# Quarter products for tile 0's expert rows, a third key buffer, and last rows taken singly

## The chip, the cores and the metric

The kernel runs on one core of a Trainium2 chip. The metric is device time in microseconds (us), the median of several executions; lower is better. Before the change it is 1051.12 us (3 runs, 1049.81 to 1052.68).

The engines are PE (TensorE, matrix products; PEld is its weight load), DVE (VectorE), ACT (ScalarE), POOL (GpSimd) and SP (which issues DMAs here). Each runs its own program, and they wait for one another on semaphores. All DMA queues share 16 DMA engines.

## The reference

One layer of a decoder for 256 prompt tokens and 8 sample tokens, with width 1024, in float32: a joint input projection; native sparse attention and block-sparse attention over paged caches of 1024 past positions; a gated merge and an output projection; layer norm; then a retrieval of experts (PEER) and a second layer norm. The part of the reference that matters most here is the retrieval:

```python
sv, si = lax.top_k(s, PEER_TOPK)                 # 8 heads, 2 x 128 keys, best 16 of each
fs, fpos = lax.top_k(cand, PEER_TOPK)            # best 16 of the 256 pairs
eidx = jnp.take_along_axis(cidx, fpos, axis=-1)  # of 16384 experts
g = jax.nn.softmax(fs, axis=-1)
act = gelu(einsum('nd,nhkd->nhk', xb, u_tab[eidx]))
return einsum('nhk,nhkd->nd', (g * act), v_tab[eidx])
```

Each token takes 8 x 16 = 128 experts, each with a row of u and a row of v, 1024 numbers each.

## The kernel before, in words

Tokens are worked on in three tiles: tile 0 and tile 1 are 128 prompt tokens each, one to a partition, and tile 2 is the 8 sample tokens.

*Attention with the past keys.* After the input projection PE runs through 16 steps (4 head pairs times 4 kinds) of prompt attention. Between the steps it takes one of 16 key chunks of the sample tokens (`decode_scores`, L1141 and L1144): 8 samples times 2 halves, 4 pages of 320 KB each. A chunk lies in one of two sets of the tile `pages` (the back of `ring`); chunk c uses set c % 2. SP loads pages 0 and 1 of a chunk and POOL pages 2 and 3 (`load_chunk`, L438 and L439), in loops whose page numbers are read from a table through registers; before each load the queue waits for `kv_used` of the set, which PE raises when it is done with the chunk there. Behind the last chunk in POOL's queue stand the load of the window values `win_v` (L609) and then the value pages (`load_values`, L458), which use the same space as the keys and wait for the last two chunks. On SP the merge weights 2 to 4 are loaded behind chunk 1, then come the key loop and the value pages, and between these the other merge weights (`merge_gate`, L1056).

*Expert rows.* For tile 0, then tile 1, POOL issues one gather for each of the 128 expert places: 128 rows of 8 KB, into one of 8 slots of `uv_rows` (L653). A pair of slots makes a group. For a group VectorE makes two dot products of the u half with the token (L2058), ACT the gelu (L865), two weights (L871: gate weight times gelu) and two 128x128 diagonal matrices (L875), and PE adds the v half times the diagonal into PSUM (L1443: two matmuls of 512 columns per row, each in two passes since it is f32). After that the slots are free (`v_used`) and POOL gathers into them again. Tile 0's sum lies in banks 4 and 5, tile 1's in 6 and 7. Between the groups of tile 0 PE also makes query features (L1315) and key scores (L1429, L1334) of later heads, at places written out in `FIRST_AT` and `OTHERS_AT`. After three heads of tile 1 come 8 gathers for the sample tokens (L1444). Tile 0's second layer norm (`tile_out`) is spread over groups 4 to 6 of tile 1's seventh head. Its source is PSUM.

*The end.* PE waits for both diagonals of the last group, adds the left half columns of both rows, then the right ones; VectorE's layer norm of tile 1 (L1914 to L1927) and the output follow.

Of the kernel before, what the change touches and what calls it, by code (L numbers as in the profile page):

```python
# [25 lines left out]
P = 128  # L26
# [36 lines left out]
PGW = 640  # L63
STRIP = 32
# [132 lines left out]
def hybrid_layer(nc, a):  # L197
    ctx = ExitStack()
    with ctx:
# [30 lines left out]
        vpages = (pages, pages2)  # L230

# [98 lines left out]
        class Scratch:  # L330
# [47 lines left out]
        pm_sb, pmt_mm, pslt_mm = (sem(n) for n in ("pm_sb", "pmt_mm", "pslt_mm"))  # L378
        winpg_in, winv_in = sem("winpg_in"), sem("winv_in")
        kv_in = [sem("kv_in0"), sem("kv_in1")]  # L380
        kvp_in = [sem("kvp_in0"), sem("kvp_in1")]
        kv_used = [sem("kv_used0"), sem("kv_used1")]
# [4 lines left out]
        dmax_sb, dexp_sb, imp_rd, imp_mm, pd_sb, pdt_mm, pdt_sb, pnew_mm, pnz_sb = (  # L387
            sem(n) for n in ("dmax_sb", "dexp_sb", "imp_rd", "imp_mm", "pd_sb", "pdt_mm", "pdt_sb", "pnew_mm", "pnz_sb"))
# [12 lines left out]
        ss_out, ss_in = sem("ss_out"), sem("ss_in")  # L401
        diag_sb, nm_sb, y_sb, dve_go = sem("diag_sb"), sem("nm_sb"), sem("y_sb"), sem("dve_go")
        sum0_mm = sem("sum0_mm")
        nrm_sb, csh_sb = sem("nrm_sb"), sem("csh_sb")
# [13 lines left out]
        wo_in, lnT_in = [sem("wo_in0"), sem("wo_in1")], sem("lnT_in")  # L418
        out_w, out_kv, out_y = sem("out_w"), sem("out_kv"), sem("out_y")
# [13 lines left out]
        def load_chunk(eng, places, b, first_page, buf, uses, landed):  # L433

            if uses is not None:
                eng.wait_ge(kv_used[buf], uses)
            for g in places:
                page = eng.value_load(ptab[0:1, bass.ds(b * NPG + (first_page + g), 1)], min_val=0, max_val=79)  # L438
                eng.dma_start(pages[:, buf * 4 + g:buf * 4 + g + 1, :],  # L439
                              a["pack_kv"][0, bass.ds(page, 1), :, :].rearrange("a p c -> p a c")).then_inc(landed[buf], 16)  # L440

        def load_values(eng, places, b):

            if b == 0:
                for half in range(2):

                    eng.wait_ge(kv_used[half], NB)
# [15 lines left out]
        def _(sp):  # L463
# [29 lines left out]
            for half in range(2):  # L493
                if half == 0:
                    load_chunk(sp, range(4), 0, 0, 0, None, kv_in)
                    sp.dma_start(a["win_sample"][:, 0:511, :], a["win_state"][:, 1:512, :]).then_inc(out_w, 16)

                    sp.wait_ge(w_used, W_MRG)
                    load_chunk(sp, range(4), 1, 0, 1, None, kv_in)
                    for n in range(W_MRG + MRG_EARLY, W_MRG + MRG_EARLY + PGRING):  # L500
                        weight(n)
                with sp.Fori(1 - half, NB // 2) as i:
                    for r in range(2):
                        load_chunk(sp, range(2), i * 2 + r, 4 * half, r, i + NB // 2 * half, kv_in)
# [25 lines left out]
            sp.dma_start(lnT[:, :, :], a["ln1_T"]).then_inc(lnT_in, 16)  # L530
# [29 lines left out]
            sp.dma_start(s_scr.rearrange("b (n k) -> b n k", k=P), feat[0:NB, 0:16, 0:P]).then_inc(ss_out, 16)  # L560
# [4 lines left out]
            sp.wait_ge(ss_out, 16)  # L565
            sp.dma_start(feat[0:ROWS_S, 0:2, 0:P], s_scr.rearrange("b (h i k) -> (b h) i k", h=NH, i=2)).then_inc(ss_in, 16)
# [4 lines left out]
            sp.wait_ge(out_y, 96)  # L571
            sp.wait_ge(out_w, 16)
# [4 lines left out]
        def _(pool):  # L577
# [27 lines left out]
            for half in range(2):  # L605
                with pool.Fori(1 - half, NB // 2) as i:
                    for r in range(2):
                        load_chunk(pool, range(2, 4), i * 2 + r, 4 * half, r, i + NB // 2 * half, kvp_in)
# [70 lines left out]
        def _(act):  # L679
# [147 lines left out]
            act.wait_ge(lnT_in, 16)  # L827
# [145 lines left out]
            for q in range(GROUPS):  # L973
                head_group(1, 7, q)
                if q == 1:
                    deviation(2)
            deviation(1)
# [3 lines left out]
        def _(pe):  # L981
# [144 lines left out]
            def decode_scores(c):  # L1126

                half, b = divmod(c, NB)
                if c == 0:
                    pe.wait_ge(qbd_sb, 1)  # L1130
                if c == NB:

                    pe.wait_ge(kev_sb, 1)
                pe.wait_ge(kv_in[c % 2], 64 + 32 * (c // 2))
                if c > 1:
                    pe.wait_ge(kvp_in[c % 2], 32 * (c // 2))
                f, l = b == 0, b == NB - 1
                chunk = pages[:, (c % 2) * 4:(c % 2) * 4 + 4, :]
# [7 lines left out]
                last.then_inc(kv_used[c % 2], 1)  # L1146
# [43 lines left out]
            mm(ps[0:ROWS, 2, 0:NCMP_D], cst[0:ROWS, C_GSUM:C_GSUM + ROWS], pc, start=True, stop=True).then_inc(imp_mm, 1)  # L1190
# [7 lines left out]
            last.then_inc(pmt_mm, 1)  # L1198
# [5 lines left out]
            last.then_inc(pslt_mm, 1)  # L1204
# [3 lines left out]
            mm(ps[0:NB, 6, 328:344], cst[0:ROWS, C_SELB:C_SELB + 8], small[0:ROWS, 72:88], start=True, stop=True).then_inc(pnew_mm, 1)  # L1208
# [222 lines left out]

            def residual(tt):

                for c in range(2):
# [11 lines left out]
            def add_rows(tt, h, q):  # L1446

                for s in range(UNROLL):
                    slot = (q % TURN_G) * UNROLL + s

                    pe.wait_ge(diag_sb, h * TOPK + (SLOTS * turn0(tt, h) + q * UNROLL + s + 1))
                    stop = tt == 0 and isinstance(h, int) and s == UNROLL - 1 and h == 7 and q == GROUPS - 1
                    for c in range(2):
                        last = add_row(tt, diag[:, kept(tt, h, q), s, :], slot, c, stop)
                    last.then_inc(v_used, 1)
# [19 lines left out]
            def add_last_rows():  # L1475

                pe.wait_ge(diag_sb, SLOTS * TURNS)
                at = kept(1, 7, GROUPS - 1)
                for s in range(UNROLL):
                    last = add_row(1, diag[:, at, s, :], SLOTS - UNROLL + s, 0, s == UNROLL - 1)  # L1480
                last.then_inc(sum0_mm, 1)
                for s in range(UNROLL):
                    add_row(1, diag[:, at, s, :], SLOTS - UNROLL + s, 1, s == UNROLL - 1).then_inc(v_used, 1)
# [78 lines left out]
        def _(dve):  # L1562
# [123 lines left out]
            def key_half(half):  # L1686

                dve.wait_ge(kv_used[1], 4 * (half + 1))
# [64 lines left out]
            dve.wait_ge(imp_mm, 1)  # L1753
# [43 lines left out]
            dve.wait_ge(pmt_mm, 1)  # L1797
            into_strips(big[:, 12288:14336], ps[:, 7, :])
            dve.wait_ge(pslt_mm, 1)
            into_strips(big[:, 14336:16384], ps[:, 2, :])  # L1800
            dve.wait_ge(pdt_mm, 1)
# [4 lines left out]
            dve.wait_ge(pnew_mm, 1)  # L1806
# [48 lines left out]
            dve.wait_ge(x_in, 32)  # L1855
# [11 lines left out]
            dve.wait_ge(lnT_in, 16)  # L1867
# [288 lines left out]
            def sample_scores():  # L2156

                dve.wait_ge(ss_in, 16)
                find(2, 0, 0)
# [11 lines left out]
            def tile_out(tt, part):  # L2171

                src = ps[0:NB, 0:2, :] if tt == 2 else ps[:, 4 + 2 * tt:6 + 2 * tt, :]
                done = (v_used, SLOTS * (P // 8, TURNS, SAMPLE_TURN + 1)[tt])
# [149 lines left out]
```

## Time and profile before

| | |
|---|---|
| median of 3 runs | 1051.12 us |
| profiled execution | 1055.24 us |
| its span, first to last instruction | 1053.6 us |
| PE busy, PEld busy | 919.2 us, 528.8 us |
| VectorE, ScalarE, GpSimd busy | 612.9, 358.3, 399.7 us |
| moved by DMA | 386.02 MB, mean 366 GB/s |

The rows come from one profiled execution, whose time is a little above the median. Busy time of an engine is a sum over stages with different limits; so views of single stretches are read. In a timeline row the bracket at the end tells how long the engine had been idle and what ended that.

### The profile page before, as it was taken

Reading aid. Unit: us, or ns where it says so; the run is one execution under the profiler, and the core shown is the slowest. Engines: PE = TensorE matmul, PEld = TensorE weight load, DVE = VectorE, ACT = ScalarE, POOL = GpSimd, SP = SyncE. Lnnn points to the kernel's source line nnn. Section 1 sums busy time; section 2 is a strip of 40 time slices with the busy share of each in tenths; the row PEclk is TensorE's granted clock in tenths of the full one; section 3 lists DMA queues with packets and bytes.
Section 4 is the critical chain, followed back from the end, with each engine's and each line's share of the span. In section 5 each row is a group of like instructions: output and inputs, shape, how many; then the busy total and the mean of one; then the engine's idle time right before and its main releaser. Section 6 shows DMA issues by size and latency. Waiting matters only on the chain.

```text
span 1053.6 us, 14148 instructions
## 1 busy us (share of the span) xinstructions
PE 919.2 (87%) x4019; PEld 528.8 (50%) x4019; DVE 612.9 (58%) x1581; ACT 358.3 (34%) x1108; POOL 399.7 (38%) x448
## 2 busy tenths in 40 slices
PE   7999988899899998989999999877777887777775
PEld 6886566666476964546555555332332222232222
DVE  0001266580013787877877777677886577767664
ACT  1223144421010532544434434333423232332432
POOL 3320122232200534434564444553354454455440
PEclk9999999999999999999999999999999999999999
DMA  8984598898979599999999999999999999999994
GB/s 329 325 301 177 210 321 282 289 331 313 398 264 373 204 421 419 407 420 369 413 422 421 422 421 419 415 419 413 395 406 422 393 424 421 421 421 422 421 423 170
DMA packets 78274, 386.02 MB, mean 366 GB/s; under 512 B 9090, under 2 KB 17802, under 8 KB 44100
## 3 DMA queue, kind: packets, MB, share of 16 engines
q0 software_dynamic: 46320, 309.65, 72.3%
q1 hardware_dynamic: 27236, 69.75, 18.6%
q10 hardware_dynamic: 4656, 5.86, 1.6%
q8 instruction: 30, 0.49, 0.2%
q14 instruction: 32, 0.26, 0.1%
HBM read 382.19 MB, written 7.23 MB: 370 GB/s over the span
## 4 chain that ended last, share of the span: by engine, by line
PE 47%; DMA 32%; DVE 8%; issue 7%; ACT 4%; POOL 2%; POOLq 1%; SPq 0%; DVEq 0%; ACTq 0%
DMA big<-peer_uv,idx_r 27%; PE ps L1443 16%; PE ps L997 8%; PE ps L1056 4%; DVE big L2058 4%; PE ps L1315 3%; PE ps L1262 3%; PE ps L1034 3%; DMA ring<-pack_kv 3%; POOL big L653 2%; PE ps L1284 1%; ACT wts L871 1%; DMA pg_r<-pack_kv 1%; ACT kv_n L875 1%; PE ps L1141 1%
## 5 line engine op out<-in xcount | busy, mean ns | idle before, releaser
L1443 PE MATMUL ps<-big,kv_n 128*128 128x512 f32 x1024 | 474.2, 607 | 103.9 <-ACT kv_n L875 103.7
L653 POOL DMA_INDIRECT big<-peer_uv,idx_r x264 | 300.9, 1140 | 353.9 <-PE ps L1443 281.7
L2058 DVE CUSTOM_DVE_ANT_0 big<-big,x_n 128x1024 f32<-128x1024 f32 x256 | 312.1, 1226 | 136.6 <-DMA big<-peer_uv,idx_r 133.0
L1443 PEld LDWEIGHTS ps<-big,kv_n 128*128 128x128 f32 x1024 | 186.5, 191 | 354.8 <-issue 188.3
L865 ACT ACTIVATE gel<-dots 128x2 f32<-128x2 f32 x132 | 26.9, 203 | 358.6 <-DVE dots L2058 358.2
L875 ACT ACTIVATE kv_n<-cst,wts 128x128 f32<-128x128 f32 (+1 forms) x264 | 90.8, 391 | 4.3
L997 PE MATMUL ps<-xT_r,ring 128*128 128x264 f32 x368 | 84.2, 393 | 5.3 <-DMA xT_r<-xT 5.3
L997 PEld LDWEIGHTS ps<-xT_r,ring 128*128 128x128 f32 x368 | 71.1, 194 | 17.9 <-DMA ring<-wall 5.5
L871 ACT ACTIVATE wts<-gk,gel 128x1 f32<-128x1 f32 (+1 forms) x256 | 61.5, 287 | 12.2
L1056 PE MATMUL ps<-xT_r,ring 128*128 128x264 f32 x256 | 62.1, 399 | 0.2 <-DMA ring<-wall 0.2
L1574 DVE COPY kv_n<-ps 128x512 f32<-128x512 f32 x4 | 2.8, 692 | 95.4 <-PE ps L1016 95.4
L1056 PEld LDWEIGHTS ps<-xT_r,ring 128*128 128x128 f32 x256 | 48.8, 195 | 10.6 <-issue 2.2
L430 POOL DMA_DIRECT2D big<-pack_cmp x42 | 22.6, 539 | 44.7 <-issue 44.7
L1817 DVE TENSOR_TENSOR big<-ps,cst 128x128 f32<-128x128 f32 x2 | 0.6, 292 | 66.8 <-PE ps L1249 66.8
L439 POOL DMA_DIRECT2D ring<-pack_kv x28 | 15.2, 541 | 56.8 <-issue 56.8
L1034 PE MATMUL ps<-big,ring 128*128 128x512 f32 x64 | 30.6, 604 | 0.0
L1262 PE MATMUL ps<-feat_r,ring 128*128 128x128 f32 (+1 forms) x256 | 30.3, 278 | 0.4 <-ACT kv_n L835 0.4
L1262 PEld LDWEIGHTS ps<-feat_r,ring 128*128 128x128 f32 x256 | 29.6, 191 | 1.9 <-ACT feat_r L738 0.9
L751 ACT ACTIVATE big<-big,small 128x128 f32<-128x128 f32 (+2 forms) x64 | 26.1, 410 | 9.7 <-DVE small L1650 6.6
L688 ACT ACT_TABLE_LOAD x11 | 14.1, 1283 | 42.7 <-PE ps L997 42.7
L624 POOL TENSOR_TENSOR feat_r<-kv_n,feat_r 128x136 f32<-128x136 f32 x6 | 3.6, 595 | 60.5 <-ACT kv_n L822 60.5
L738 ACT ACTIVATE feat_r<-ps 128x264 f32<-128x264 f32 x10 | 3.9, 391 | 61.3 <-PE ps L1056 61.3
(399 smaller groups left out, 1058.3 us busy)
## 6 DMA issues: line engine op xcount, KB each, us to landing
ring<-wall SPq DMA_DIRECT2D x56, 512.0 KB, 6.9
ring<-pack_kv SPq DMA_DIRECT2D x52, 320.0 KB, 5.2
ring<-pack_kv POOLq DMA_DIRECT2D x44, 320.0 KB, 5.0
big<-pack_cmp POOLq DMA_DIRECT2D x42, 128.0 KB, 4.2
pg_r<-pack_kv SPq DMA_DIRECT2D x16, 320.0 KB, 7.8
pg_r<-pack_kv POOLq DMA_DIRECT2D x16, 320.0 KB, 6.6
big<-peer_uv,idx_r POOLq DMA_INDIRECT x264, 10.5
big<-wall SPq DMA_DIRECT2D x2, 2048.0 KB, 11.9
```

Of the source, the lines that this page charges most:

```text
L653: pool.indirect_dma_start(uv_rows[:, slot, :], None, a["peer_uv"], off).then_inc(uv_in[slot], 16)
L751: nc.scalar.activation(v, v, ACT.Exp, bias=small[:, 8 * (s % 2) + i:8 * (s % 2) + i + 1], accum_out=small[:, 8 * (s % 2) + 4 + i:8 * (s % ...
L865: nc.scalar.activation(gel[:, q, :], dots[:, q, :], ACT.Gelu).then_inc(gel_sb, 1)
L871: own.loose(nc.scalar.activation(wts[:, q, s:s + 1], weight_of(s), ACT.Copy, scale=gel[:, q, s:s + 1]))
L875: nc.scalar.activation(out, src, ACT.Copy, scale=wts[:, q, s:s + 1]).then_inc(diag_sb, 1)
L997: last = mm(ps[:, j % 2, 0:T], ring[:, j, k * P:(k + 1) * P], xT[:, k, :], start=(k == 0), stop=(k == KD - 1))
L1034: mm(ps[:, 4 + 2 * c + g, :].rearrange("p (a n) -> p a n", n=8), w, ct[:, :, c, g, i, :], start=(i == 0), stop=(i == 7))
L1056: last = mm(ps[:, MRG_BANK[i], 0:T], ring[:, W_SLOT[n], k * P:(k + 1) * P], xT[:, k, :], start=(k == 0), stop=(k == KD - 1))
L1262: last = mm(ps[:, bank + m, cols], ring[:, W_SLOT[w], (m * 4 + k) * P:(m * 4 + k + 1) * P], oT[:, m * 4 + k, cols], start=(k == 0), stop=( ...
L1315: last = mm(ps[:, n % 2, cols], query_block(n, k), of[:, k, cols], start=(k == 0), stop=(k == KD - 1))
L1443: return mm(ps[:, 4 + 2 * tt + c, :], at, row, start=False, stop=stop)
L2058: v.tensor_tensor_reduce(out=uv_rows[:, slot, 0:D], in0=uv_rows[:, slot, 0:D], in1=hrow, scale=1.0, scalar=0.0, op0=ALU.mult, op1=ALU.add, ...
```

## The change

Three edits.

1. A third set for key chunks, in `big` from column 8192 on, which is otherwise the place of the window values. Chunk c uses set c % 3 and waits for the third chunk before it; the loops are written out with constant page numbers; chunk 2 is loaded without a wait, on SP ahead of merge weights 2 to 4. POOL's load of the window values waits for chunk 14.
2. Each row of tile 0 is added as four products of 64x64 quarters, two on the diagonal blocks for each half of the columns. Token half `half` and column half `c` go to bank `4 + half`, partitions `64 * (half ^ c)`, so that the right column half lies swapped. In group 2 of tile 1's seventh head ACT copies the four parts back, in order, into `x_n[:, 0, :]`; the second layer norm of tile 0 reads them there.
3. In the last group of tile 1 the diagonals get the gate weight ahead of the dots, and each row has its own gelu, one scaling of its diagonal, and its own two matmuls, as it comes.

Some semaphores are merged, too. The core of the diff:

```diff
+        key_sets = [pages[:, 0:4, :], pages[:, 4:8, :], big[:, 8192:8192 + 4 * PGW].rearrange("p (g c) -> p g c", g=4)]
...
+        def load_chunk(eng, places, c, landed):
+            half, b = divmod(c, NB)
+            buf = c % KEY_SETS
+            if c >= KEY_SETS:
+                eng.wait_ge(kv_used[buf], c // KEY_SETS)
             for g in places:
-                page = eng.value_load(ptab[0:1, bass.ds(b * NPG + (first_page + g), 1)], min_val=0, max_val=79)
+                at = b * NPG + 4 * half + g
+                page = eng.value_load(ptab[0:1, at:at + 1], min_val=0, max_val=79)
...
+            load_chunk(sp, range(4), 1, kv_in)
+            load_chunk(sp, range(2), 2, kv_in)
+            for n in range(W_MRG + MRG_EARLY, W_MRG + MRG_EARLY + PGRING):
+                weight(n)
+            for c in range(KEY_SETS, 2 * NB):
+                load_chunk(sp, range(2), c, kv_in)
...
+            for c in range(2, 2 * NB):
+                load_chunk(pool, range(2, 4), c, kvp_in)
+            pool.wait_ge(kv_used[2], 5)
             pool.dma_start(win_v, ...)
...
+                if q == 2:
+                    act.wait_ge(v_used, SLOTS * (P // 8))
+                    for c in range(2):
+                        for half in range(2):
+                            tokens, at = slice(half * HD, (half + 1) * HD), HD * (half ^ c)
+                            nc.scalar.copy(x_n[tokens, 0, c * 512:(c + 1) * 512], ps[at:at + HD, 4 + half, :]).then_inc(back_sb, 1)
...
+            def last_weights():
+                g, q, column = SLOTS * TURNS // UNROLL - 1, kept(1, 7, GROUPS - 1), 7 * TOPK + TOPK - UNROLL
+                act.wait_ge(v_used, g * UNROLL + (UNROLL - GROUPS * UNROLL))
+                for s in range(UNROLL):
+                    own.loose(nc.scalar.activation(diag[:, q, s, :], ident, ACT.Copy, scale=gk[:, 1, column + s:column + s + 1]))
+                own.settle()
+                for s in range(UNROLL):
+                    act.wait_ge(dot_sb, g * UNROLL + s + 1)
+                    own(nc.scalar.activation(gel[:, q, s:s + 1], dots[:, q, s:s + 1], ACT.Gelu))
+                    nc.scalar.activation(diag[:, q, s, :], diag[:, q, s, :], ACT.Copy, scale=gel[:, q, s:s + 1]).then_inc(diag_sb, 1)
...
+            def quarters(at, row, start, stop):
+                for c in range(2):
+                    for half in range(2):
+                        tokens = slice(half * HD, (half + 1) * HD)
+                        to = HD * (half ^ c)
+                        last = mm(ps[to:to + HD, 4 + half, :], at[tokens, tokens], row[tokens, c * 512:(c + 1) * 512], start=start, stop=stop,
+                                  tile_position=(half * HD, to))
+                return last
...
             def add_last_rows():
-                pe.wait_ge(diag_sb, SLOTS * TURNS)
                 at = kept(1, 7, GROUPS - 1)
                 for s in range(UNROLL):
+                    pe.wait_ge(diag_sb, SLOTS * TURNS - UNROLL + s + 1)
...
             def tile_out(tt, part):
+                if tt == 0:
+                    return layer_norm(0, part, x_n[:, 0, :], ((back_sb, 2), (back_sb, 4)))
```

## Rows read from the trace of the kernel before

**Rows 1.** The page's 40 slices of the span, busy tenths.
```profile
PE   7999988899899998989999999877777887777775
...
DMA  8984598898979599999999999999999999999994
```

**Rows 2.** PE's waits, 142 to 214 us: total, times, longest.
```profile
PE ps L1141 <- DMA ring<-pack_kv: 5.4, 8, 1.2
```

**Rows 3.** Timeline of PE in the key steps: start, length, line.
```profile
161.20 1.06 PE L1141 MATMUL ps<-ring,big 128*32 128x512 f32 x8 [1.05 <-DMA ring<-pack_kv]
...
163.90 0.92 PE L1087 MATMUL ps<-feat_r 64*128 64x256 f32 x8
...
165.56 1.06 PE L1141 MATMUL ps<-ring,big 128*32 128x512 f32 x8
...
169.85 1.07 PE L1141 MATMUL ps<-ring,big 128*32 128x512 f32 x8
```

**Rows 4.** The chain that ended last, 150 to 236 us: start, length, what.
```profile
152.47 0.25 PE ps L1144 x8
...
155.26 5.81 DMA ring<-pack_kv
...
225.73 8.69 DMA ring<-wall
```

**Rows 5.** Windows: PE, PEld, DVE, ACT, POOL busy (count); PEclk, DMA share, GB/s.
```profile
155.00:160.00 5.00, 4.38 (x44) 3.03 (x42) 3.78 (x11) 2.33 (x9) 1.08 (x2) 1.00 0.83 282
...
255.00:260.00 5.00, 5.00 (x40) 3.99 (x33) 0.00 (x0) 0.20 (x1) 2.16 (x4) 1.00 1.03 400
```

**Rows 6.** Windows of 10 us in tile 0's expert rows.
```profile
470.00:480.00 10.00, 10.00 (x42) 5.69 (x41) 7.21 (x10) 5.78 (x18) 2.33 (x3) 1.00 1.01 419
480.00:490.00 10.00, 10.00 (x49) 6.45 (x48) 7.50 (x12) 4.46 (x19) 5.55 (x5) 1.00 0.91 349
490.00:500.00 10.00, 10.00 (x52) 6.73 (x51) 7.26 (x25) 2.91 (x14) 4.42 (x4) 1.00 0.99 360
500.00:510.00 10.00, 10.00 (x26) 4.53 (x25) 8.75 (x25) 2.53 (x10) 4.79 (x5) 1.00 0.99 398
```

**Rows 7.** Timeline of PE in the same stretch.
```profile
475.63 3.60 PE L1443 MATMUL ps<-big,kv_n 128*128 128x512 f32 x8
...
479.69 2.05 PE L1315 MATMUL ps<-xT_r,ring 128*128 128x128 f32 x16
481.58 3.60 PE L1443 MATMUL ps<-big,kv_n 128*128 128x512 f32 x8
```

**Rows 8.** Timeline of all engines at the end.
```profile
1038.15 3.70 PE L1443 MATMUL ps<-big,kv_n 128*128 128x512 f32 x8 [1.27 <-ACT kv_n L875]
...
1040.56 1.23 DVE L2058 CUSTOM_DVE_ANT_0 big<-big,x_n 128x1024 f32<-128x1024 f32 x1 [1.12 <-DMA big<-peer_uv,idx_r]
...
1042.12 0.48 ACT L871 ACTIVATE wts<-gk,gel 128x1 f32<-128x1 f32 x2
1042.64 0.69 ACT L875 ACTIVATE kv_n<-cst,wts 128x128 f32<-128x128 f32 x2
...
1043.38 3.70 PE L1443 MATMUL ps<-big,kv_n 128*128 128x512 f32 x8 [1.53 <-ACT kv_n L875]
```

**Rows 9.** Timeline of POOL, the load of the window values.
```profile
206.79 0.91 POOL L609 DMA_DIRECT2D big<-win_vr  x1
```

**Rows 10.** Timeline of ACT in tile 1's seventh head.
```profile
961.47 1.05 ACT L962 COPY pg_r<-ps 128x512 f32<-128x512 f32 x2
...
970.01 0.20 ACT L865 ACTIVATE gel<-dots 128x2 f32<-128x2 f32 x1 [3.44 <-DVE dots L2058]
```

**Rows 11.** Windows of 2 us in tile 1's expert rows.
```profile
748.00:750.00 2.00, 0.29 (x1) 0.30 (x2) 1.86 (x7) 1.38 (x5) 1.39 (x2) 0.99 1.02 426
750.00:752.00 2.00, 2.00 (x3) 0.68 (x3) 1.97 (x4) 0.00 (x0) 0.51 (x1) 0.50 1.06 414
...
756.00:758.00 2.00, 2.00 (x6) 0.76 (x4) 1.77 (x6) 0.56 (x3) 1.70 (x2) 1.00 0.88 287
758.00:760.00 2.00, 1.92 (x5) 0.68 (x4) 1.76 (x5) 1.95 (x4) 0.76 (x2) 1.00 0.88 344
```

More of the change, by code:

```diff
@@ L63 @@
 PGW = 640
+KEY_SETS = 3
 STRIP = 32
@@ L377, in hybrid_layer @@
         psl_sb = sem("psl_sb")
-        pm_sb, pmt_mm, pslt_mm = (sem(n) for n in ("pm_sb", "pmt_mm", "pslt_mm"))
+        pm_sb = sem("pm_sb")
         winpg_in, winv_in = sem("winpg_in"), sem("winv_in")
-        kv_in = [sem("kv_in0"), sem("kv_in1")]
-        kvp_in = [sem("kvp_in0"), sem("kvp_in1")]
-        kv_used = [sem("kv_used0"), sem("kv_used1")]
+        kv_in = [sem(f"kv_in{i}") for i in range(KEY_SETS)]
+        kvp_in = [sem(f"kvp_in{i}") for i in range(KEY_SETS)]
+        kv_used = [sem(f"kv_used{i}") for i in range(KEY_SETS)]
         vp_in = [[sem(f"vp_in{s}{q}") for q in range(4)] for s in range(2)]
@@ L431, in load_segment @@
                           a["pack_cmp"][bass.ds(page, 1), :, :].rearrange("a p k -> p a k")).then_inc(landed, 16)
-        def load_chunk(eng, places, b, first_page, buf, uses, landed):
-            if uses is not None:
-                eng.wait_ge(kv_used[buf], uses)
+        def load_chunk(eng, places, c, landed):
[3 more added lines that the diff above has]
+                eng.wait_ge(kv_used[buf], c // KEY_SETS)
             for g in places:
-                page = eng.value_load(ptab[0:1, bass.ds(b * NPG + (first_page + g), 1)], min_val=0, max_val=79)
-                eng.dma_start(pages[:, buf * 4 + g:buf * 4 + g + 1, :],
+                at = b * NPG + 4 * half + g
+                page = eng.value_load(ptab[0:1, at:at + 1], min_val=0, max_val=79)
+                eng.dma_start(key_sets[buf][:, g:g + 1, :],
                               a["pack_kv"][0, bass.ds(page, 1), :, :].rearrange("a p c -> p a c")).then_inc(landed[buf], 16)
@@ L444, in load_values @@
             if b == 0:
-                for half in range(2):
-                    eng.wait_ge(kv_used[half], NB)
+                eng.wait_ge(kv_used[0], 6)
+                eng.wait_ge(kv_used[1], 5)
             if b == 1:
@@ L491, in _ @@
             sp.wait_ge(w_used, W_CONV)
[L493 to L504, printed above, removed]
+            load_chunk(sp, range(4), 0, kv_in)
+            sp.dma_start(a["win_sample"][:, 0:511, :], a["win_state"][:, 1:512, :]).then_inc(out_y, 16)
+            sp.wait_ge(w_used, W_MRG)
+            load_chunk(sp, range(4), 1, kv_in)
[4 more added lines that the diff above has]
+                load_chunk(sp, range(2), c, kv_in)
             sp.wait_ge(s_sb_, 4 * NPAIR - 1)
@@ L826, in _ @@
             other_parts(1)
-            act.wait_ge(lnT_in, 16)
+            act.wait_ge(x_in, 48)
             features(0)
@@ L976, in _ @@
                     deviation(2)
+            last_weights()
             deviation(1)
@@ L1133, in decode_scores @@
                     pe.wait_ge(kev_sb, 1)
-                pe.wait_ge(kv_in[c % 2], 64 + 32 * (c // 2))
+                held, turn = c % KEY_SETS, c // KEY_SETS
+                pe.wait_ge(kv_in[held], 32 * (turn + 1) + (32 if held < 2 else 0))
                 if c > 1:
-                    pe.wait_ge(kvp_in[c % 2], 32 * (c // 2))
+                    pe.wait_ge(kvp_in[held], 32 * (turn if held < 2 else turn + 1))
                 f, l = b == 0, b == NB - 1
-                chunk = pages[:, (c % 2) * 4:(c % 2) * 4 + 4, :]
+                chunk = key_sets[held]
                 for j in range(NPAIR):
@@ L1145, in decode_scores @@
                               chunk[:, g, 512:640], start=b % 4 == 0, stop=b % 4 == 3, tile_position=(0, g * STRIP))
-                last.then_inc(kv_used[c % 2], 1)
+                last.then_inc(kv_used[held], 1)
             scores(0, 0, 0)
@@ L1189, in _ @@
             pe.wait_ge(imp_rd, 1)
-            mm(ps[0:ROWS, 2, 0:NCMP_D], cst[0:ROWS, C_GSUM:C_GSUM + ROWS], pc, start=True, stop=True).then_inc(imp_mm, 1)
+            mm(ps[0:ROWS, 2, 0:NCMP_D], cst[0:ROWS, C_GSUM:C_GSUM + ROWS], pc, start=True, stop=True).then_inc(pdt_mm, 1)
             merge_gate(2)
@@ L1197, in _ @@
                 last = mm(ps[:, 7, g * ROWS:(g + 1) * ROWS], pm[:, g * P:(g + 1) * P], cst[:, C_PERM:C_PERM + ROWS], start=True, stop=True)
-            last.then_inc(pmt_mm, 1)
+            last.then_inc(pdt_mm, 1)
             merge_gate(4)
@@ L1203, in _ @@
                 last = tp(ps[:, 2, g * ROWS:(g + 1) * ROWS], psl[:, g * P:(g + 1) * P], cst[0:ROWS, 0:ROWS])
-            last.then_inc(pslt_mm, 1)
+            last.then_inc(pdt_mm, 1)
             for g in range(4):
@@ L1430, in other_keys @@
                 last.then_inc(sc_mm, 1)
+            def quarters(at, row, start, stop):
[6 more added lines that the diff above has]
+                return last
             def residual(tt):
+                if tt == 0:
+                    quarters(alpha_id, x_n[:, 0, :], True, False)
+                    return
                 for c in range(2):
@@ L1452, in add_rows @@
                     stop = tt == 0 and isinstance(h, int) and s == UNROLL - 1 and h == 7 and q == GROUPS - 1
-                    for c in range(2):
+                    if tt == 0:
+                        last = quarters(diag[:, kept(tt, h, q), s, :], uv_rows[:, slot, D:2 * D], False, stop)
+                    for c in range(2 if tt else 0):
                         last = add_row(tt, diag[:, kept(tt, h, q), s, :], slot, c, stop)
@@ L1475, in add_last_rows @@
             def add_last_rows():
-                pe.wait_ge(diag_sb, SLOTS * TURNS)
                 at = kept(1, 7, GROUPS - 1)
                 for s in range(UNROLL):
[L1480 to L1483, printed above, removed]
+                    pe.wait_ge(diag_sb, SLOTS * TURNS - UNROLL + s + 1)
+                    final = s == UNROLL - 1
+                    left = add_row(1, diag[:, at, s, :], SLOTS - UNROLL + s, 0, final)
+                    if final:
+                        left.then_inc(sum0_mm, 1)
+                    add_row(1, diag[:, at, s, :], SLOTS - UNROLL + s, 1, final).then_inc(v_used, 1)
             pe.wait_ge(h_sb, 1)
@@ L1686, in key_half @@
             def key_half(half):
-                dve.wait_ge(kv_used[1], 4 * (half + 1))
+                dve.wait_ge(kv_used[(7, 15)[half] % KEY_SETS], (7, 15)[half] // KEY_SETS + 1)
                 lo = slice(half * 512, (half + 1) * 512)
@@ L2171, in tile_out @@
             def tile_out(tt, part):
-                src = ps[0:NB, 0:2, :] if tt == 2 else ps[:, 4 + 2 * tt:6 + 2 * tt, :]
-                done = (v_used, SLOTS * (P // 8, TURNS, SAMPLE_TURN + 1)[tt])
+                if tt == 0:
+                    return layer_norm(0, part, x_n[:, 0, :], ((back_sb, 2), (back_sb, 4)))
+                src = ps[0:NB, 0:2, :] if tt == 2 else ps[:, 6:8, :]
+                done = (v_used, SLOTS * (TURNS, SAMPLE_TURN + 1)[tt - 1])
                 layer_norm(tt, part, src.rearrange("p a b -> p (a b)"), ((sum0_mm, 1) if tt == 1 else done, done))
```

45 lines of the change are left out of this document (20 added, 25 removed).

## The prediction, made before the result was known

> **What bounds the kernel now.** I read the page's slices first. The DMA line is at 9 from the middle of the run to its last slice, while PE, at 9 before, drops to 7 or 8 there [rows 1]. So there are two regimes: a first 360 us in which PE is busy and waits now and then, and the expert rows, in which 264 gathers of 1 MB each (128 rows of 8 KB) follow one another and PE, ScalarE and VectorE only have to give the slots back in time. In the first regime a microsecond counts if PE waited for it, in the second only if the gathers stopped for it, and behind the last gather the plain chain counts. The three edits lie in these three places.
>
> Keys: the waits of PE over the sixteen key chunks have one large entry, 5.4 us in 8 waits of L1141 for a key page [rows 2]. The timeline shows the steps: before the L1141 at 161.20 PE idled 1.05 us, and without a wait the next two follow after 4.36 and 4.29 us (165.56, 169.85) [rows 3]. The chain says why: chunk 2 is done with its set at 152.72, GpSimd issues the second page of the chunk that takes the set at 155.26, it lands 5.81 us later [rows 4]. That is 8.35 us from release to landing, and with two sets PE comes back after two steps less the product of one, 2 x 4.3 - 1.3 = 7.3 us: 1.05 short. DMA is not full here: 0.83 share and 282 GB/s, where the value pages later move at 400 [rows 5].
>
> Tile 0: from 470 to 500 PE is busy all the time and the gathers fall from 419 to 349 and 360 GB/s [rows 6]. In the timeline a group of two rows takes PE 3.43 us (the 3.60 less what overlaps the next), then come a key and a query product, and the next group starts 5.95 us after the last (475.63 to 481.58) [rows 7]; two gathers at 421 GB/s take 4.98 us (2 x 1.0486 MB). PE falls behind by 1 us a group, and the gathers run dry. Elsewhere PE has room.
>
> End: the last dot ends at 1041.79, then ScalarE makes a gelu, two weights and two diagonals, PE starts both rows at 1043.38 and ends at 1047.1, VectorE's statistics follow [rows 8].
>
> **Part 1, third key set.** A chunk that comes three steps ahead has, from the release of its set, three steps less its own product: 3 x 4.25 - 1.3 = 11.5 us, against 8.35 needed. So all eight waits should go: -5.4 us. What is late next? VectorE and ScalarE: in the steps without a wait PE found their results ready, in the steps with one I can't see it; I leave 0.4 us with them. DMA must move the same bytes in 65 us instead of 70, 282 x 70/65 = 304 GB/s, which lies under the 400 of [rows 5]. Chunk 2 now loads at 131 to 135 us beside the window keys and weights (1.3 MB more, about 3.3 us of queue); on SP it is put ahead of three merge weights that PE takes only after the keys (L1056, after L1185), so nothing near waits. Its set lies where the window values go, so their load waits for chunk 14: 1.4 us later against the keys than at present (206.79) [rows 9]; behind it in GpSimd's queue stand the value pages, which wait for chunk 15 anyway. PE wants the window values only after the weight that lands at 234.42. That weight, 8.69 us under way [rows 4], stands at the end of PE's path: it moves with the keys only if that backlog is no larger. Chunk 15 will have landed before the window values start, where now both queue together, so I see it no later. Constants in place of the loops' registers: nothing, the issue is not the bound any more. Bounds: 0 (the backlog eats it) to -6.1 (the 0.7 us after the half-way chunk also). I take **-5.0**.
>
> **Part 2, quarters.** Per row of tile 0 two matmuls of 128x128 by 512 become four of 64x64 by 512; f32 takes two passes each. Do they run side by side? The trace has both halves of it: L1141, four strips of 32 columns, does 8 instructions of 512 columns in 1.06 us, of which two passes in a row would be 0.86; L1087, pairs on different 64 rows, ends 8 instructions of 256 columns in 0.92 us, half of what they'd take in line [rows 3]. So four quarters should cost 0.86 us and some 0.2 to start, a group of two rows 1.92 instead of 3.43. The dense steps fall from 5.95 to 4.4 us, under 4.98, and the gathers need not run dry. What that gives is what they lost: (421-349)/421 x 10 + (421-360)/421 x 10 + (421-398)/421 x 10 = 1.7 + 1.45 + 0.55 = 3.7 us [rows 6]. The other 60 or so us of PE time that go in tile 0 give nothing, for the gathers run at 420 there. Bounds: up to -5.8 (there are six such dense groups, each 0.97 us late), down to +3 (three falls of the clock that hurt, below). I take **-3.7**.
>
> The swapped halves come back by four ScalarE copies of 64x512 from PSUM in tile 1's seventh head. A copy of 128x512 takes 0.53 us there (1.05 for two), so 2.1 us; ScalarE idles 3.44 us before each gelu [rows 10]. Hidden: 0; with no cover at all it would be +2.1. VectorE then reads its statistics from SBUF instead of PSUM, in the same groups and under the same gathers: 0.
>
> **Part 3, last rows one by one.** The diagonals are made from the gate weight beforehand, so behind the last dot stand one gelu (0.20 [rows 10]) and one scaling (0.41 of the 0.69 for two): row 7 is ready at 1042.5 instead of 1043.34. Row 6 is ready at about 1040.2, but PE is on the group before until 1041.85 (1038.15 + 3.70) [rows 8]. Then it runs on: 4 passes of 0.43 = 1.72 to 1043.57 for row 6 and 1.72 more to 1045.3 for row 7, against 1047.1 now. That is **-1.8**; bounds -2.6 (PE free at 1042.5) and -0.8 (only the shorter ScalarE chain). The statistics of the first half column end before the second half is summed, so the rest of the chain moves whole. The merged semaphores: 0, a wait less on SP at the end.
>
> **Sum.** The profiled execution is 1055.24 (span 1053.6 and 1.64 around). -5.0 - 3.7 - 1.8 = -10.5 gives 1044.7 there. The median of the runs shown is 1051.12, 4.1 lower; on that scale it is 1040.6.
>
> **Rivals.**
> (a) The keys' gain is given back: the waits at L1141 go but the merge weight or the value pages land no earlier, because DMA is still full there. For: the 8.69 us that half a megabyte takes [rows 4]. Against: the last chunk's pages are out of that queue earlier, and the stretch before has 0.17 of its DMA time idle [rows 5]. Time: -3.7 - 1.8 = -5.5, 1045.6.
> (b) The quarters run two by two, or the dips at 480 come from elsewhere, so tile 0 gains nothing: -6.8, 1044.3. For: no row here has row halves and column halves at once. Against: each alone runs side by side.
> (c) The clock takes it, slower than before. PE loses half its work in tile 0 and will stand idle some 3 us in a group without a query. In tile 1, where it has 3.70 us of work in 4.98, a slice with 0.29 of 2 us busy was followed by a granted clock of 0.50 (1.2 GHz), and six us later the gathers fell to 287 and 344 GB/s: (134 + 77)/421 x 2 = 1.0 us lost [rows 11]. At that price the 10.5 are gone from the 11th fall that hurts on; 16 would give 1056.6. Against: two quarter rows at 1.2 GHz take 2 x 1.72 + 0.3 = 3.75 us, what they take now at 2.4, so only a fall under a query makes PE later than it is today; and PE is then busy, after which the clock came back each time in tile 1.
> The Trainium skill, page "TensorE: Matmul & The Clock Gate", section "HAM oscillation — how this bites in real kernels", says that an engine that pauses between bursts drops to half clock and pays it again in each burst. The trace agrees in tile 1 [rows 11]; by that rule tile 0 would show many more falls than now, which is case (c) if each of them cost the 1.0 us.
> (d) The quarters don't overlap at all: 8 passes of 0.43 are 3.43 us a row and 6.86 a group, with 28 queries and keys of 2.2 us each 64 x 6.86 + 62 = 501 us of PE in the 64 x 4.98 = 319 of tile 0: +182 - 6.8, about 1226. Against: [rows 3].
>
> **How the numbers follow.** Forecast 0.62, (a) 0.16, (b) 0.12, (c) 0.06 with a part of it ending near no change, (d) 0.02; 0.02 for what I don't see. The likeliest gives 1040.6. Range: all upper bounds together are -14.5 (1036.6), with the scatter of the runs 1035.5; at the other end (a) and (b) with their own scatter, 1047.8. Faster by over 0.3% (3.2 us, about what a measurement can tell): the forecast, (a) and (b) without their tails, 0.88; within 0.06; slower 0.06.
>
> **What would show it.** Waits of L1141 for key pages near 0, steps of 4.2 to 4.4 us, the first gather 5 us earlier; the quarters' 16 instructions in about 1.9 us, no gather rate under 400 between 450 and 520 us; end of the last sums 4.7 us after the last gather lands instead of 6.6; a copy group in ScalarE with idle time left. Wrong if: the first gather starts as late as now although the waits are gone (a); PE groups of tile 0 stay near 3.4 (b) or 6.9 (d); PEclk under 1 in many slices of tile 0 with gather rates under 400 behind them (c).

## The result, and the profile after

The changed kernel takes 1043.5 us (median of 9 runs, 1040.79 to 1053.08) beside 1051.12 us before (9 runs, 1048.5 to 1052.68): a ratio of 0.9939, 95% interval 0.9916 to 0.9961. The two medians lie 7.6 us apart; the ratio alone is worth 6.4 us. Run twice more later it gave 0.9944 [0.9921, 0.9967] and 0.9929 [0.9902, 0.9956]. The forecast was 1040.6 in a range of 1035.5 to 1047.8. The profiled execution took 1049.46 us (span 1047.8) against 1055.24 (1053.6): 5.8 less, where the forecast's sum had 10.5. Both profiled executions are slower than their medians.

The slices of the page, as in [rows 1]:

```profile
PE   7999999999899987678777677867777987777776
...
DMA  8984599789979599999999999999999899999995
```

PE has more idle time from the fifteenth slice to the twenty-fifth, and DMA stays full there. The page's line of the granted clock, at 9 tenths or more in all 40 slices before, now shows 8 in seven slices and 7 in one.

Keys: PE's waits between 142 and 214 us (total, times, longest), which answer [rows 2]. The waits for key pages are gone:

```profile
PE ps L1142 <- issue: 0.8, 1, 0.8
...
PE ps L1163 <- DVEq L1737: 0.5, 1, 0.5
```

PE's timeline in the key steps, beside [rows 3]: steps of 4.47, 4.16 and 4.09 us without a wait for a page; in the second line the chunk comes out of the new set in `big`.

```profile
160.87 1.06 PE L1163 MATMUL ps<-ring,big 128*32 128x512 f32 x8
...
165.34 1.07 PE L1163 MATMUL ps<-big 128*32 128x512 f32 x8
...
169.50 1.06 PE L1163 MATMUL ps<-ring,big 128*32 128x512 f32 x8
...
173.59 1.06 PE L1163 MATMUL ps<-ring,big 128*32 128x512 f32 x8
```

Tile 0: the windows of [rows 6], and PE's timeline as in [rows 7]:

```profile
470.00:480.00 10.00, 9.69 (x82) 5.90 (x84) 7.29 (x11) 7.19 (x22) 5.24 (x5) 1.00 1.01 420
480.00:490.00 10.00, 9.08 (x78) 5.43 (x71) 7.16 (x22) 3.54 (x15) 6.03 (x5) 1.00 1.02 420
490.00:500.00 10.00, 7.33 (x38) 2.13 (x34) 8.81 (x26) 2.90 (x11) 3.91 (x5) 0.83 1.01 422
500.00:510.00 10.00, 5.86 (x50) 2.98 (x42) 8.22 (x20) 2.50 (x10) 4.61 (x5) 1.00 1.01 419
```

```profile
475.29 1.95 PE L1460 MATMUL ps<-big,kv_n 64*64 64x512 f32 x16 [0.31 <-ACT kv_n L877]
...
477.49 1.95 PE L1337 MATMUL ps<-xT_r,ring 128*128 128x128 f32 x16
479.37 1.95 PE L1460 MATMUL ps<-big,kv_n 64*64 64x512 f32 x16
```

The sixteen quarter instructions of two rows take 1.95 us where eight full ones took 3.60. The dense step is 4.08 us, and the dips to 349 and 360 GB/s are gone.

The end, beside [rows 8]: the group before and both last rows are one block of PE (L1478), the last diagonal (ACT, L991) is ready while it runs, and the last statistics (L1951) start 4.77 us after the last dot does.

```profile
1034.18 7.13 PE L1478 MATMUL ps<-big,kv_n 128*128 128x512 f32 x16 [1.27 <-ACT kv_n L877]
...
1036.58 1.23 DVE L2095 CUSTOM_DVE_ANT_0 big<-big,x_n 128x1024 f32<-128x1024 f32 x1 [1.11 <-DMA big<-peer_uv,idx_r]
...
1038.09 0.40 ACT L991 ACTIVATE kv_n<-kv_n,gel 128x128 f32<-128x128 f32 x1
...
1041.35 0.70 DVE L1951 BATCH_NORM_STATS2 stats<-ps 128x6 f32<-128x512 f32 x1 [0.16 <-PE ps L1478]
```

The swapped halves: ACT's four copies fit into the idle time of [rows 10], of which 1.18 us is left before the next gelu.

```profile
972.26 2.38 ACT L978 COPY x_n<-ps 64x512 f32<-64x512 f32 x4
975.81 0.20 ACT L867 ACTIVATE gel<-dots 128x2 f32<-128x2 f32 x1 [1.18 <-DVE dots L2095]
```

So each edit does what it says, and still the profiled executions lie only 5.8 us apart. The first gather starts at 355.87 us instead of 359.22, 3.4 earlier and not 5.0; from it to the last dot 680.7 us pass instead of 681.3; from the last dot's start to the span's end 11.3 instead of 13.0. Parts of two of the three terms have got lost on the way.

### The profile page after: what moved, and what is told of

Same layout as the page of the kernel before. It is cut to its first block, busy times and chain, and to the rows that moved or that the text cites. A ratio compares the mean times of both kernels' runs of the same rounds, so it can differ in the third digit from the quotient of the medians.

```text
span 1047.8 us, 15081 instructions
## 1 busy us (share of the span) xinstructions
PE 860.6 (82%) x4535; PEld 475.9 (45%) x4535; DVE 613.5 (59%) x1581; ACT 358.7 (34%) x1113; POOL 402.1 (38%) x448
## 4 chain that ended last, share of the span: by engine, by line
PE 44%; DMA 32%; DVE 9%; issue 7%; ACT 4%; POOL 3%; SPq 0%; ACTq 0%; DVEq 0%; POOLq 0%
DMA big<-peer_uv,idx_r 30%; PE ps L1018 8%; PE ps L1478 7%; PE ps L1460 5%; DVE big L2095 4%; PE ps L1077 4%; POOL big L655 3%; PE ps L1284 3%; PE ps L1055 3%; PE ps L1337 2%; PE ps L1163 1%; PE ps L1306 1%; ACT wts L873 1%; DMA pg_r<-pack_kv 1%; PE ps L1108 1%
## 5 line engine op out<-in xcount | busy, mean ns | idle before, releaser
L655 POOL DMA_INDIRECT big<-peer_uv,idx_r x264 | 306.2, 1160 | 350.8 <-PE ps L1460 138.4
L1478 PE MATMUL ps<-big,kv_n 128*128 128x512 f32 x512 | 243.6, 622 | 79.0 <-ACT kv_n L877 78.9
L1460 PE MATMUL ps<-big,kv_n 64*64 64x512 f32 x1024 | 149.6, 707 | 82.8 <-ACT kv_n L877 82.8
L1478 PEld LDWEIGHTS ps<-big,kv_n 128*128 128x128 f32 x512 | 95.5, 195 | 226.9 <-ACT kv_n L877 129.2
L1460 PEld LDWEIGHTS ps<-big,kv_n 64*64 64x64 f32 x1024 | 36.6, 147 | 150.6 <-ACT kv_n L877 123.0
L1018 PEld LDWEIGHTS ps<-xT_r,ring 128*128 128x128 f32 x368 | 71.1, 194 | 18.3 <-DMA ring<-wall 5.9
L1077 PEld LDWEIGHTS ps<-xT_r,ring 128*128 128x128 f32 x256 | 48.6, 194 | 10.5 <-issue 2.0
```

Source lines behind the costliest of these rows:

```text
L655: pool.indirect_dma_start(uv_rows[:, slot, :], None, a["peer_uv"], off).then_inc(uv_in[slot], 16)
L1018: last = mm(ps[:, j % 2, 0:T], ring[:, j, k * P:(k + 1) * P], xT[:, k, :], start=(k == 0), stop=(k == KD - 1))
L1077: last = mm(ps[:, MRG_BANK[i], 0:T], ring[:, W_SLOT[n], k * P:(k + 1) * P], xT[:, k, :], start=(k == 0), stop=(k == KD - 1))
L1460: last = mm(ps[to:to + HD, 4 + half, :], at[tokens, tokens], row[tokens, c * 512:(c + 1) * 512], start=start, stop=stop, tile_position=(ha ...
L1478: return mm(ps[:, 4 + 2 * tt + c, :], at, row, start=False, stop=stop)
```

## The experiments

### Each edit alone

The first two runs keep one edit of the change and undo the other two; the third, on another chip, keeps the second one (an earlier form of it, e2, gave no time). In short, with lines left out; e1 is set against the change:

```diff
# e1: key_sets, KEY_SETS = 3 and load_chunk(eng, places, c, landed) kept
...
-                    if tt == 0:
-                        last = quarters(diag[:, kept(tt, h, q), s, :], uv_rows[:, slot, D:2 * D], False, stop)
...
-            last_weights()
...
# e3: only last_weights() and the new add_last_rows() kept
# e6: only quarters(), the four copies and tile_out from x_n kept
```

e1, the third key set alone:

> The third key set alone (with the written-out loops and merged semaphores); tile 0 and the last rows as before. Theory A (each part pays in its own place, and what is missing to the forecast is lost to TensorE's clock later): waits of the key products for pages gone, first gather 3.3 to 5 us earlier than the 359.2 of before, median 3 to 5 us under before, spread of the runs about as small as before (some 4 us). Theory B (the missing 3 us are the keys': the full DMA behind the keys gives the gain back): first gather under 2 us earlier, median less than 2 us under before.

Measured: 1050.75 us against 1056.17, ratio 0.9947 [0.9925, 0.9968], -5.6 us. First gather at 353.23 us, 6.0 earlier than in the profile of before. Both are more than either theory said; the first gathers of the five profiles without the third set lie between 353.4 and 359.2 us, so one pair of profiles settles little.

e3, the last rows alone:

> The last rows one by one alone. Both theories: the span behind the last landing is 11.2 us instead of 13.1, median 1.8 us under before, spread as before (4 us).

Measured: 1052.69 against 1056.17, ratio 0.9971 [0.9945, 0.9996], -3.1 us, more than the term of 1.8; 11.3 us from the last dot to the end, 13.0 in e1. The 1.8 us stand in each of the profiles with this edit (11.2 to 11.3 us, against 13.0).

e6, the quarters alone:

> The quarter products with the copies back alone (one semaphore merged to make room for the new one). Dots of the 128th gather 2 to 4 us earlier after the first gather than without quarters (337 instead of 339 to 341). Theory A: most of it is lost again in tile 1, whose falls of the clock cost 4 to 6 us with or without quarters, so the median is 1 to 3 us under before. Theory B: 3.7 us under before, since tile 1 has no reason to change.

Measured: 1048.7 against 1050.46, ratio 0.9978 [0.9954, 1.0002]: -2.3 us, with an interval that reaches no change; that is A's range, and it does not exclude B's 3.7. 678.4 us from first gather to last dot.

The three ratios multiply to 0.990, about -11 us and so near the forecast's sum. Their intervals together leave that uncertain by 0.004, which does not exclude the 0.993 to 0.994 of the changed kernel; whether the edits cost each other something is not shown by the medians.

### Does the clock take the rest of tile 0's gain?

With the quarters PE stands at half clock (1.2 GHz) for 95.6 us of the expert rows in the profile of after, 13.7 before. Products with a zero tile, added into accumulators that are open anyway, keep PE at work and leave the sums as they are.

```diff
+            def filler(banks):
+                for bank in banks:
+                    mm(ps[:, bank, :], zero[:, :], cst[:, 0:512], start=False, stop=False)
...
+                if 7 < g < 63 and g not in FIRST_AT and g not in OTHERS_AT:
+                    filler((4, 5))          # e4, e7: tile 0
...
                     add_rows(1, h, q)
+                    filler((6,))            # e7, e8: tile 1
```

e7 and e8 also sum the sample rows with diagonals 128 wide instead of 8. e8 is the kernel before with the filler of tile 1.

> The changed kernel, with two more products of 128x128 by 512 with weights of zero behind each group of tile 0 that has no query (groups 9 to 62), into the banks of its sum, so that TensorE has 1.7 us more work there and is hardly idle longer than before the change. Theory A (falls of the clock take what is missing): granted clock back to about 0.98, no more falls in tile 0 but a few; median 1040 to 1042 and a spread nearer to that of before (4 us) than to that of the changed kernel (12 us). Theory B: the clock is back but the median stays at 1043 to 1044 with the spread of the changed kernel. If the filler is in the way: gathers under 400 GB/s in tile 0, and slower than the changed kernel.

> The changed kernel once more, beside the parts on one chip. In the parts' profiles the expert rows from the first gather to the last landing took 681.3 us before, 682.9 with the keys alone, 683.6 with the last rows alone, 680.7 in the changed kernel; up to the 128th gather 339 to 341 without quarters, 337 with them. Theory A (clock): ratio to before 0.988 to 0.992, spread of 8 us or more. Theory B (keys give back): the ratio is about that of the keys alone times that of the last rows alone, 0.992, too; the two differ in the quarters' own run.

> The changed kernel with the zero products in tile 0, one zero product of 512 columns behind each group of tile 1 up to its seventh head, and the sample tokens' products made 128 columns of weights wide instead of 8 (the further rows of the result are not read). Theory A: no falls of the clock between the first gather and the last head of tile 1, no gather rates under 400 in tile 1, the rows from the 128th gather to the last 4 to 5 us shorter (338 to 340 us instead of 343.6); median 4 to 6 us under the changed kernel, spread under 5 us. Theory B: as the changed kernel, since the gathers set the pace. If the zero products are in the way (TensorE 4.3 of 4.98 us): slower than the changed kernel by up to 5 us.

> The kernel before with the zero products in tile 1 and the wide sample products alone. Theory A: tile 1's rows 2 to 4 us shorter than the 342 of before, median 2 to 4 us under before and a smaller spread, although nothing of the change is in it. Theory B: no difference from before.

Measured: e4 0.9902 [0.9874, 0.9931]; e5, the change unedited, 0.9944 [0.9921, 0.9967]; e7 0.9955 [0.9928, 0.9982]; e8 1.0006 [0.9984, 1.0028]. Time at half clock in the expert rows: 34.1, 102.4, 27.3 and 6.8 us. From first gather to last dot: 681.3, 678.8, 680.2 and 680.5 us. So most of the falls went in e4 and e7 and half of them in e8, and the rows took as long, as B had it for e7 and e8: no cost of the falls shows in the rows. (The fillers put work in the place of the idle time; that a gain of the clock and a cost of the fillers cancel each other is not excluded by these runs alone.) e5's ratio lies outside the 0.988 to 0.992 that both theories gave. One stretch of tile 0, in the change and then in e7 (the columns are those of [rows 5]):

```profile
450.00:460.00 10.00, 7.66 (x37) 2.98 (x30) 7.76 (x19) 3.98 (x15) 3.76 (x4) 0.51 1.02 424
```

```profile
450.00:460.00 10.00, 7.38 (x53) 3.44 (x51) 7.99 (x18) 2.91 (x11) 4.89 (x5) 1.00 1.02 424
```

Half clock or full, the gathers run at 424 GB/s. Two quarter rows at half clock take 3.69 us in that stretch of the change:

```profile
454.46 3.69 PE L1460 MATMUL ps<-big,kv_n 64*64 64x512 f32 x16 [2.34 <-ACT kv_n L877]
```

e4's better ratio has no source in the rows of its profile: its first gather is at 349.92 us, the others' at 354 to 356. That pointed to the stages ahead of the experts.

### What happens to the keys' gain

Over the nine profiles taken so far, the first gather came later the longer PE had stood at half clock ahead of it. The next three runs take this away with three products of zeros in PE's waits there.

```diff
+            def filler(bank, n, own=True):
+                mm(ps[:, bank, 0:n], zero[:, :], cst[:, 0:n], start=own, stop=own)
...
+                else:
+                    filler(4, 512)               # before the first values
...
+            filler(1, 384)                       # before the selected transposes
...
+                    if b == 5 and first > 0:
+                        filler(moba, 512, False) # before the second half of its pages
+                        filler(moba, 64, False)
```

> The changed kernel with products of zeros put into three of TensorE's waits ahead of the expert rows: 128x512 before the first group's values (a wait of 1.45 us), 128x384 before the selected transposes (1.63 us) and 128x576 before the sixth sample's second half of value pages (3.06 us). Theory A (the missing part of the keys' 5.0 us was taken by falls of the granted clock in the stages ahead of the experts, where TensorE's path sets the time: over nine profiles the first gather lies 0.52 us later per us at half clock, and 4.3 us earlier with the third buffer): fewer falls ahead of the first gather (3.4 us at half clock or less, 13.6 in the profile of the change), first gather at 350 to 351.5 us (355.87 without), median 2 to 5 us under the changed kernel's, 1041 to 1044 if the kernel before has 1050. Theory B (the missing part is given back by the pages' transfers, whatever the clock): first gather stays at 353.5 to 356 us, median as the changed kernel's.

> The kernel before with the same three products of zeros. Theory A: first gather at 353.5 to 356 us (359.22 without, with 10.2 us at half clock ahead of it), 4.3 to 5.0 us later than that of the changed kernel with the same products, since the keys' part is all there at one clock; median 1.5 to 3.5 us under the kernel before. Theory B: the two first gathers lie 3 us or less apart, and the median is the kernel before's.

> The kernel before with the third key buffer alone and the same products of zeros. Both theories want its first gather where that of the changed kernel with these products lies, within 1 us, and its last dot and tail as in the kernel before (rows 682 to 683, tail 13.0). Theory A: first gather 350 to 351.5 us, median 5 to 8 us under the kernel before. Theory B: 353.5 to 356 us, median 3 to 5 us under it.

Measured: e9 1043.48 us, 0.9926 [0.9895, 0.9956]; e10 1050.3, 0.9983 [0.9958, 1.0008]; e11 1049.22, 0.9970 [0.9947, 0.9992]. In e9 and e10 the clock does not fall at all ahead of the first gather, in e11 once (3.4 us). First gathers at 349.41, 353.38 and 351.76 us. e11's first gather lies 2.35 us behind e9's, where both theories wanted 1 us at most; its ratio is worth 3.2 us, B's figure. The pair without a fall, e10 and e9, lies 3.97 us apart, between what A and what B said, and 0.7 of that stands already at the first key chunk (141.10 and 140.39 us). The rest is in PE's waits from 120 to 350 us, first of e10, then of e9:

```profile
PE ps L1142 <- DMA ring<-pack_kv: 5.4, 7, 2.0
...
PE ps L1247 <- DMA pg_r<-pack_kv: 0.7, 1, 0.7
```

```profile
PE ps L1269 <- DMA pg_r<-pack_kv: 2.0, 2, 1.8
...
PE ps L1164 <- DMA ring<-pack_kv: 0.7, 1, 0.7
```

Key pages (L1142, then L1164) are waited for 4.7 us less, and value pages (L1247, then L1269) 1.3 us more. The wait for value pages was there before the change as well; in the same view of before and of after, without fillers, it is:

```profile
PE ps L1237 <- DMA pg_r<-pack_kv: 3.6, 2, 3.2
```

```profile
PE ps L1259 <- DMA pg_r<-pack_kv: 3.2, 2, 3.1
```

The windows of the value products, e10 first, then e9:

```profile
252.00:262.00 10.00, 10.00 (x78) 7.27 (x74) 0.00 (x0) 0.78 (x2) 2.15 (x4) 1.00 1.03 398
262.00:272.00 10.00, 10.00 (x96) 6.41 (x85) 0.89 (x2) 0.39 (x1) 3.23 (x6) 1.00 1.03 399
```

```profile
252.00:262.00 10.00, 10.00 (x74) 6.85 (x72) 0.89 (x2) 0.74 (x2) 1.72 (x4) 1.00 1.03 399
262.00:272.00 10.00, 9.19 (x79) 5.30 (x78) 0.00 (x0) 0.78 (x2) 3.23 (x7) 1.00 1.03 398
```

DMA is full in both at the same 398 or 399 GB/s. But the loads move with PE: in all 14 profiles the page that ends the long wait is the last of SP's four for the sixth sample, issued 28.7 to 28.9 us behind the first value product, with the third key set or without. The chain of e10, then of e9, shows it under way:

```profile
266.11 11.01 DMA pg_r<-pack_kv
```

```profile
260.75 12.41 DMA pg_r<-pack_kv
```

In before and after it is 12.77 and 12.54 us. It lands 39.7 to 41.5 us behind the first value product without the third set and 40.4 to 42.1 with it; GpSimd's pages of the same sample are there 3 to 5 us sooner in every profile. So one page of SP's queue, which carries the merge weights too, comes 0.8 us later on the mean, with ranges that overlap. Why it does is not shown. In the profile of the change the wait stands like this, and behind it the 128-column products take 0.65 us instead of 0.40, at half clock:

```profile
274.61 0.40 PE L1263 MATMUL ps<-pg_r,big 128*32 128x128 f32 x8
278.07 1.11 PE L1259 MATMUL ps<-pg_r,big 128*32 128x512 f32 x8 [3.06 <-DMA pg_r<-pack_kv]
278.95 0.65 PE L1263 MATMUL ps<-pg_r,big 128*32 128x128 f32 x8
```

The last two runs, side by side on one chip, ask whether the fillers help the whole time: the change unedited, and e9 again.

> The changed kernel unedited, beside the next run on one chip. Theory A (each microsecond at half clock ahead of the experts puts the first gather 0.52 us later): 1 to 4 falls there, first gather at 349.4 us plus 1.2 to 2.4 per fall, 351 to 356 us; median 1045 to 1047 if the kernel before has 1051. Theory C (what the clock costs ahead of the experts is made up behind the first gather): median as in the next run, within 1 us.

> The changed kernel with the three products of zeros ahead of the experts, again. Theory A: no or one fall there, first gather at 349 to 351.5 us, median 1.5 to 4 us under that of the unedited changed kernel beside it. Theory C: the first gather as early, but the median within 1 us of the unedited one's.

Measured: 1045.42 us, 0.9929 [0.9902, 0.9956], and 1044.59 us, 0.9919 [0.9894, 0.9943]; first gathers at 355.15 and 352.98 us (13.7 and 3.4 us at half clock ahead of them). The order of the first gathers is A's, though the second is later than A's 349 to 351.5; the medians lie 0.8 us apart, which is C's figure, and the intervals overlap almost wholly. A version with fillers is not shown to be faster than the change.

### The account

The stages of all 14 profiles (before, after and twelve experiments), sorted by whether the kernel has the edit; means, with lowest and highest, read from the starts of the named instructions (dots counted from 0, so dot 128 is tile 1's first):

| stretch | without | with | difference |
|---|---|---|---|
| first to sixteenth key chunk | 70.6 (70.1 to 71.2) | 66.4 (65.8 to 66.8) | -4.2 |
| sixteenth chunk to first value product | 26.5 | 26.7 | +0.2 |
| first to last sample's value products | 59.2 (58.1 to 61.4) | 60.8 (58.8 to 62.4) | +1.6 |
| last value products to first gather | 57.9 | 57.9 | 0.0 |
| first gather to dot 64 | 177.5 (176.4 to 179.3) | 174.1 (173.6 to 175.0) | -3.4 |
| dot 64 to dot 128 | 161.6 (161.1 to 162.7) | 162.7 (162.6 to 163.0) | +1.1 |
| dot 128 to the last dot | 342.6 (342.0 to 343.1) | 342.9 (342.1 to 343.7) | +0.3 |
| last dot to the end | 13.0 | 11.3 | -1.8 |

The first four rows set 9 profiles with the third key set against 5 without, the dots 8 with the quarters against 6. The last row sets 8 with the last rows taken singly against 6. The sum, before rounding, is -6.2; the unedited change's ratios in its three comparisons are worth -5.9 to -7.5 us. The +1.6 of the value products has two halves, by where it arises: 0.8 up to the sixth sample's second half of pages, where the wait is, and 0.8 behind it, because a fall of the clock sits there in 6 of 9 profiles with the edit and in 1 of 5 without (19.8 to 20.4 us from there on with a fall, 18.3 without). Why it sits there more often with the edit is not shown: the waits ahead of it overlap, 0.7 to 3.6 us without the edit and 2.0 to 4.1 with it.

## Why the prediction was right, and where its sum was too large

**Keys: mechanism right, 5.0 us forecast, 4.2 in the key steps and 2.5 at the last value products.** The 8.35 us from release to landing and the 11.5 a third set gives were the right pair of numbers: the waits are gone and the steps are 4.1 to 4.5 us. The step that gave too much is "What is late next?". It saw the weight at the end of PE's path move with the keys, which it did (26.5 and 26.7 us), and chunk 15 land no later, but it took the value stage to move along whole. The loads of that stage do, for the page that PE waits for is issued 28.7 to 28.9 us behind the first value product in every profile. Of the 1.6 us lost on the mean half arises where PE waits for it, the other half is the clock behind that wait; the prediction priced neither, though 3.6 us of that wait stand in the trace of before. Rival (a) named the value pages and a full DMA; it gave back all 5.0 where 1.6 went. DMA is full there ([rows 5], 400 GB/s at a share of 1.03), but whether that, or what stands in SP's queue, makes the page later is open: no run took bytes out of that stage or moved a load from one queue to the other.

**Tile 0: 3.7 us forecast, 3.4 up to dot 64, 1.9 at the end of the rows.** The quarters overlap (1.95 us for a group, forecast 1.92), the dips are gone, no window of 10 us from 450 to 520 us is under 419 GB/s. The step that gave too much is the one that took the stalls' loss as the gain of the whole: 1.1 us are lost between dots 64 and 128, where every profile with the quarters takes 162.6 to 163.0 us, with filler or without, and the six others 161.1 to 162.7. What holds these gathers is not settled: PE has idle time, and with the fillers of e4 and e7 the figure stays though most falls are gone. Rivals (b) and (d) fell with the group's 1.95 us.

**Clock (rival c): came, and no cost of it shows in the rows.** Time at half clock grew from 13.7 to 95.6 us, and in e4, e7 and e8 the rows were no shorter with half of it or more away. By the forecast's price of 1.0 us a fall the gain would have been gone; the price was read from one dip behind one fall [rows 11], and e8, which halves the time at half clock of the kernel before, is 1.0006 of it. The argument "against" held: a quarter group at half clock (3.69 us, forecast 3.75) is no longer than a full one was at 2.4 GHz (3.60 to 3.70). The Trainium skill, page "TensorE: Matmul & The Clock Gate", section "HAM oscillation — how this bites in real kernels", says that a loop whose bursts of products are parted by waits falls back to half clock for every burst and pays for it each time. The trace agrees that falls come with the idle time, though not behind every pause (e3 waits 2.8 us for its value pages without one); the cost that the section puts on them does not show here behind full gathers. Ahead of the experts, where PE's path sets the time, products behind a fall do take longer (0.65 us instead of 0.40), and over the 14 profiles a fit gives 0.42 us of first gather per us at half clock and -3.75 us for the third key set, with residuals up to 1.7; the fit does not part the falls from the waits ahead of them.

**Last rows: -1.8 forecast, -1.8 measured**, in every profile with the edit. The copies show no cost, with 1.18 us of cover left.

So the sign and the range held, and the order of the parts did narrowly (2.5, 1.9 and 1.8 us). The time alone would not have told the forecast from its rivals: 1043.5 lies 2.9 us from the forecast's 1040.6, 0.8 from (b)'s 1044.3 and 2.1 from (a)'s 1045.6; what speaks for the forecast are the stages. Of the 4.3 us by which the sum of 10.5 overshoots the account's 6.2, 2.5 are the keys' and 1.8 tile 0's, most of it lost on stretches behind the edit that the forecast let move whole.

## What to carry to other kernels

When a wait is taken away, go on down the path to the next wait that the trace already shows, here the 3.6 us for value pages, and ask which load ends it, in whose queue it stands and what released it. Here gathers at full rate went on at 424 GB/s with PE at half clock, while on the path ahead of them a fall made the products behind it longer; so price a fall by the stretch it lies in. Gains of a few microseconds are better read from the stages of several profiles than from medians that scatter by as much.

## What the runs showed that was not expected

- The kernel before and e8, which do the same products up to the first gather, reach it at 359.22 and 355.97 us, with 10.2 and 6.8 us at half clock ahead of it: a program's falls of the clock, and with them its time, differ by some us from one execution to the next.
- In the six profiles with quarters and no filler in the expert rows PE stood at half clock for 92 to 102 us of them, and the last dot came no later after the first gather (678.4 to 680.7 us) than with fillers (680.2 and 681.3).
- A product of zeros in a wait does not always keep the clock: e13 still fell behind the value pages' wait, where e9, the same kernel, did not.
